# A two-layer decoder trunk: gather parts placed between the gate quarters of the first expert pair, expert totals counted later, normalization in two halves

### Which function is being tuned?

```python
mix = jnp.einsum('bsm,md->bsd', jnp.concatenate([y_sb, y_ret, y_dsa], axis=-1), w_o[l])
x = layer_norm(DEEPNORM_ALPHA * x + mix, ln1_g[l], ln1_b[l])
# grouped_moe: the router picks two of 16 experts for each token
hg = jnp.einsum('bsd,edf->bsef', x, w_gate)
hu = jnp.einsum('bsd,edf->bsef', x, w_up)
act = jax.nn.silu(hg) * hu * gates[..., None].astype(x.dtype)
ffn = jnp.einsum('bsef,efd->bsd', act, w_down)
x = layer_norm(DEEPNORM_ALPHA * x + ffn, ln2_g[l], ln2_b[l])
```

### Which lines change?

Gather parts 0 and 1 of the first pair stand ahead of gate quarter 0, the counts of tokens per expert behind them, part 2 ahead of quarter 1, and part 3 ahead of quarter 2. Each normalization of a tile is two instructions of 1024 columns; the transposes of a tile wait for one half at a time. The values of the semaphore `normed` are doubled to fit.

```diff
--- before.py
+++ after.py
@@ -846,10 +846,10 @@
                 def transpose_x(i, t):
                     for f in range(t * KT // 4, (t + 1) * KT // 4):
                         k = f % (KT // 4) * 4
-                        if k == 0:
-                            pe.wait_ge(normed, l * (2 * TILES) + (i * TILES + t + 1))
-                            if i == 0:
-                                pe.wait_ge(x_in[t], 16)
+                        if k == 0 and i == 0:
+                            pe.wait_ge(x_in[t], 16)
+                        if k in (0, KT // 2):
+                            pe.wait_ge(normed, l * (4 * TILES) + (2 * (i * TILES + t) + (1 if k == 0 else 2)))
                         if f >= BANKS:
                             wait_xt(pe, l, i, f - BANKS, f - BANKS)
                         for j in range(4):
@@ -1056,9 +1056,12 @@
                 pe.wait_ge(slot_in, l * 16 + 16)
                 mm(pb[2][:, 0:2 * N_EXPERTS], strict, c1, start=True, stop=False)
                 mm(pb[2][:, N_EXPERTS:2 * N_EXPERTS], ones, c1[:, 0, :], start=False, stop=True).then_inc(counted, 1)
-                for t in range(TILES):
-                    last = mm(pb[1][:, 0:N_EXPERTS], ones, c1[:, t, :], start=(t == 0), stop=(t == TILES - 1))
-                last.then_inc(counted, 1)
+
+                def totals():
+
+                    for t in range(TILES):
+                        last = mm(pb[1][:, 0:N_EXPERTS], ones, c1[:, t, :], start=(t == 0), stop=(t == TILES - 1))
+                    last.then_inc(counted, 1)
 
 
                 def fill(n):
@@ -1102,6 +1105,12 @@
                             wait_added(j - 2, 2, t)
                         for q in range(CHUNK_UNITS):
                             if j == 0 and bank is gate_bank:
+                                if q == 0:
+                                    fill(0)
+                                    fill(1)
+                                    totals()
+                                elif q + 1 < PER_WINDOW:
+                                    fill(q + 1)
                                 wait_copied(pe, l, q)
                             wait_unit(pe, l, u)
                             wait_unit(pe, l, u + 1)
@@ -1166,8 +1175,6 @@
                             combine(j, c)
 
 
-                for n in range(PER_WINDOW):
-                    fill(n)
                 front(0)
                 for n in range(PER_WINDOW, GATE_FILLS[1]):
                     fill(n)
@@ -1232,7 +1239,7 @@
         @block.vector
         def _(dve):
             links = [0]
-            dve.sem_inc(normed, TILES)
+            dve.sem_inc(normed, 2 * TILES)
 
             dve.memset(overs[:, :], 0.0)
             dve.memset(wr[:, KT * N_EXPERTS:(KT + 1) * N_EXPERTS], 0.0).then_inc(wr_clear, 1)
@@ -1271,8 +1278,10 @@
                     return dve.bn_aggr(mv[:, t, :], st[:, t, :, :].rearrange("p a b -> p (a b)"))
 
                 def normalize(v, t):
-                    dve.tensor_scalar(xs[:, t, :], v[:, t, :], mv[:, t, 0:1], rstd[:, t:t + 1],
-                                      ALU.subtract, ALU.mult).then_inc(normed, 1)
+                    for h in range(2):
+                        at, end = h * D_MODEL // 2, (h + 1) * D_MODEL // 2
+                        dve.tensor_scalar(xs[:, t, at:end], v[:, t, at:end], mv[:, t, 0:1], rstd[:, t:t + 1],
+                                          ALU.subtract, ALU.mult).then_inc(normed, 1)
 
                 def copy_xT(i, first, end):
 
@@ -1629,7 +1638,7 @@
 
 
             dve.wait_ge(lnp_in, DEPTH * 64 + 32)
-            dve.wait_ge(normed, DEPTH * 2 * TILES + TILES)
+            dve.wait_ge(normed, DEPTH * 4 * TILES + 2 * TILES)
             for t in range(TILES):
                 dve.tensor_tensor(xs[:, t, :], xs[:, t, :], ln_g, ALU.mult).then_inc(dve_link, 1)
                 dve.wait_ge(dve_link, DEPTH * DVE_LINKS + t + 1)
```

### What does the profiler show before the change?

The page is one execution under the profiler, slowest core; times in us unless marked ns, Lnnn a source line. Parts: engine busy times, 40 slices in busy tenths (PEclk is TensorE's granted clock), DMA queues, the critical chain, the costliest instruction groups (busy, mean ns, idle before and its releaser), DMA issues.

```text
span 2058.9 us, 20985 instructions
## 1 busy us (share of the span) xinstructions
PE 1936.7 (94%) x7744; PEld 926.1 (45%) x7745; DVE 422.1 (21%) x835; ACT 278.9 (14%) x549; POOL 110.2 (5%) x63
## 2 busy tenths in 40 slices
PE   7999999999899999999899999999999999999995
PEld 3545554444444443334254555544445334444331
DVE  0141100312421121212301411003124111212125
ACT  2111250100211110000111113301001101111000
POOL 3000003000300000000030000030003000000000
PEclk9999999999899999999999999999999999999998
DMA  9543333355499999999764333333645999999994
GB/s 345 178 140 117 127 107 131 115 186 191 162 420 421 421 421 421 420 422 421 324 241 148 123 123 123 123 123 123 244 147 231 421 421 421 421 421 421 421 421 179
DMA packets 78032, 555.16 MB, mean 270 GB/s; under 512 B 9536, under 2 KB 9920, under 8 KB 11488
## 3 DMA queue, kind: packets, MB, share of 16 engines
q1 hardware_dynamic: 74304, 538.08, 65.8%
q10 hardware_dynamic: 3136, 11.97, 1.5%
q0 software_dynamic: 480, 3.63, 0.4%
HBM read 551.55 MB, written 2.10 MB: 269 GB/s over the span
## 4 chain that ended last, share of the span: by engine, by line
issue 91%; POOL 5%; PE 2%; DMA 1%; DVE 1%; POOLq 0%; SPq 0%; DVEq 0%
POOL xs L596 2%; POOL xs L595 2%; PE pp L868 1%; DMA ring<-in_w_in 1%; POOL proj L618 0%; POOL yT L614 0%; PE pb L856 0%; POOL yT L616 0%; POOL yT L615 0%; DVE xs L1636 0%; DVE xs L1634 0%; DVE xs L1274 0%; POOL rstd L628 0%; SPq L493 0%; POOLq L589 0%
## 5 line engine op out<-in xcount | busy, mean ns | idle before, releaser
L868 PE MATMUL pp<-ring,xT 128*128 128x512 f32 (+1 forms) x1536 | 655.5, 583 | 7.7 <-DMA ring<-in_w_in 7.1
L868 PEld LDWEIGHTS pp<-ring,xT 128*128 128x128 f32 x1536 | 289.4, 192 | 327.4 <-issue 306.8
L1112 PE MATMUL pp<-ring,xT 128*64 128x512 f32 x1488 | 372.3, 594 | 5.9 <-DMA ring<-in_w_up 5.8
L1112 PEld LDWEIGHTS pp<-ring,xT 128*64 128x64 f32 x1488 | 120.6, 137 | 218.2 <-issue 216.6
L1157 PE MATMUL pb<-ring,ra 128*64 128x512 f32 x720 | 180.0, 596 | 25.4 <-DMA ring<-in_w_down 21.5
L881 PE MATMUL pp<-ring,yT 128*128 128x512 f32 x384 | 167.6, 599 | 9.3 <-ACT yT L733 6.7
L1559 DVE TENSOR_TENSOR yT<-yT,pp 128x512 f32<-128x512 f32 x128 | 87.6, 687 | 376.7 <-PE pp L1144 376.7
L1088 PEld LDWEIGHTS pb<-proj,xs 128*128 128x128 f32 x1024 | 120.0, 197 | 21.3 <-issue 21.1
L1112 PE MATMUL pp<-proj,xT 128*64 128x512 f32 x368 | 128.3, 594 | 0.2 <-DMA kvup<-in_w_up 0.2
L1088 PE MATMUL pb<-proj,xs 128*128 128x128 f32 x1024 | 125.4, 283 | 0.0
L881 PEld LDWEIGHTS pp<-ring,yT 128*128 128x128 f32 x384 | 73.4, 192 | 101.0 <-issue 97.9
(11 more groups left out here) (225 smaller groups left out, 1170.8 us busy)
## 6 DMA issues: line engine op xcount, KB each, us to landing
ring<-in_w_up SPq DMA_DIRECT2D x96, 1024.0 KB, 14.0
ring<-in_w_gate SPq DMA_DIRECT2D x90, 1024.0 KB, 21.0
ring<-in_w_down SPq DMA_DIRECT2D x90, 1024.0 KB, 18.7
ring<-in_w_in SPq DMA_DIRECT2D x88, 1024.0 KB, 4.7
ring<-in_w_o SPq DMA_DIRECT2D x32, 1024.0 KB, 4.7
proj<-in_w_gate SPq DMA_DIRECT2D x26, 1024.0 KB, 20.9
proj<-in_w_down SPq DMA_DIRECT2D x26, 1024.0 KB, 18.4
proj<-in_w_up SPq DMA_DIRECT2D x20, 1024.0 KB, 13.6
```

Source lines behind the costliest of these rows:

```text
L868: last = mm(pp[2 * (c % 2) + t][:, 0:w], xT[:, k, t * P:(t + 1) * P], w_slice(u, kk, w), start=(k == 0), stop=(k == KT - 1))
L1112: last = mm(bank[rows, :], x[:, k, rows], w_slice(u + side, kk), start=(k == 0), stop=(k == KT - 1))
```

### How long did it take before?

| | before |
|---|---|
| median of 3 runs | 2065.84 us |
| lowest to highest | 2062.99 to 2067.25 us |
| the profiled execution, its own time | 2061.21 us |
| its span in the profile | 2058.9 us |
| TensorE matmul busy | 1936.7 us (94%) |
| VectorE busy | 422.1 us (21%) |
| ScalarE busy | 278.9 us (14%) |
| GpSimd busy | 110.2 us (5%) |
| mean TensorE clock granted | 0.984 of full |

### What happened to the run time?

Run time stayed within half a per cent, down by 0.34%.

The change made the kernel faster: 2057.05 us, the median of 17 runs (2052.65 to 2057.86), against 2065.38 us for the kernel before in the same runs (2058.56 to 2070.93). The ratio is 0.9966, with a 95% interval of 0.9957 to 0.9975, so about 7.0 us are gone (5.2 to 8.9). This ratio isn't the quotient of the two medians, which lie 8.3 us apart; their quotient, 0.9960, is inside the interval too. The profiled execution took 2056.75 us, with a span of 2054.4 us; the profiled one before, 2061.21 us, was among the shorter of its kernel.

A forecast was written before the change was run, and what follows sets the result against it. The prediction took the expert stages as bound by weight loads at 421 GB/s. Gains of 0.8 (stream lead), 1.2 and 0.6 (transposes), less 0.1 (extra instructions), made 2.5 us: 2063.3 us, within 2060.3 to 2066.2.

The forecast's parts named there:

- What bounds the stage: Expert stages: they run at the weight loads' rate, 421 GB/s; the change gains what it takes off the stream's start.
- How much earlier the stream starts: Expert stage, layer 0: first gate quarter starts near 544.8 instead of 547.81; three pairs of units in about 2.5 us earlier.
- The totals: Expert stage: 1.01 us hidden in the wait for the 0/1 matrix would cost about 0.5 us openly behind the gather.
- That the lead would be lost at the next release: Weight stream: 16 units last to about 593.0, next release comes at 592.1; only 0.4 us stays per layer, rest a gap.
- 0.4 + 0.6 us for each: Each layer: 0.4 us kept from the earlier stream, plus 0.6 us from transposes starting earlier.
- The halved normalization: Transposes start half of 1.35 us earlier: 0.6 us per layer, 0.6 at second layer's start, less 0.1 at the end.
- The way to a slower time: GpSimd's four passes start some 8 us later, end near 574, delay the second pair's gather: about 2071 us; slower, chance 0.05.
- the opposite surprise: Both layers' expert stages: the 2.5 us of lead last, giving 2059.5 us; faster by over 0.2%, chance 0.22.

### Why was the forecast too small?

The forecast was 2063.3 us, 2.5 us less than before; the change took off about 7.0 us (a ratio of 0.9966, 0.9957 to 0.9975). The main cause of the gain is the earlier start of the stream of weight loads in each expert stage: by 2.9 us in layer 0 and 2.4 us in layer 1 of the profiled executions, of which the whole reached the end of the layer (3.3 and 2.3 us less from the last output-projection group to the last combining matmuls). This start was the mechanism that the forecast named. It then gave most of it back in a gap that doesn't exist.

- **What bounds the stage: right.** The expert stage runs at the rate of its loads, 421 GB/s in both kernels, and a lead of the stream is a lead of the layer. TensorE's own way isn't what became shorter: measured from the last output-projection group, the second pair's front started at 73.2 us instead of 73.0. That the early release is what counts is shown by holding back the release of the first quarter's two places alone, with the same instructions on TensorE in the same order: the first load of layer 0 was issued at 551.24 us instead of 545.95, and the kernel took 2067.40 us, a ratio to the kernel before of 1.0018 (1.0008 to 1.0028), 10.7 us above the ratio of the full change.

- **How much earlier the stream starts: about right.** The forecast had the first gate quarter start at 544.8 us and three pairs of units in 2.5 us earlier, without what the halved normalization adds. The quarter started at 542.27. Of the 5.5 us since 547.81, 1.5 are a shift of the execution that was there ahead of the expert stage, so about 4 belong to the change, 0.5 of them to the halved normalization. That is half a microsecond more than forecast. The two gather parts took 5.32 us. The granted clock has a part in this that the forecast hadn't counted: from 540 to 545 us it was 1.00 where it had been 0.73, so some of the work ran at 2.4 GHz where it had run partly at 1.2. How large that part is isn't shown, as the work stands elsewhere in that stretch. The stream lost 1.2 us of its lead again in two gaps between the quarters (1.3 in layer 1). Net of the shift the effective start moved from 553.2 to 548.8, by 2.9 us, and in layer 1 by 2.4 us; without the halved normalization's 0.5 that is 2.4 and 1.9 us against the forecast's 2.5.

- **The totals: right.** Behind the gather they took 0.52 us at full clock; 0.5 was forecast. TensorE waited 0.85 us for the 0/1 matrix in the place where they had stood.

- **That the lead would be lost at the next release: wrong, and the step that failed.** The forecast let the stream consist of the 16 units that the first front releases, 39.9 us, and so end at 593.0 us before, only 0.9 us after the next release could start new transfers. It kept 0.4 us of the lead in each layer, 0.8 us in all; with the new order of gather parts and totals alone, and the normalization in one piece, the kernel had a ratio of 0.9980 (0.9968 to 0.9991), about 4.1 us. Two more transfers of 1 MB are in that stretch, the next normalization's gain and bias rows, which ScalarE issues. The trace of the kernel before has them 7 us ahead of the supposed end of the stream:

```profile
585.77 0.34 ACTq L803 DMA_DIRECT2D proj<-in_in_g  x1
586.20 0.39 ACTq L804 DMA_DIRECT2D proj<-in_in_b  x1
```

With them the stream is 18 x 2.49 = 44.8 us long and ends at 598.0, 5.9 us after the restart at 592.1. After the change it ends at 548.8 + 44.8 = 593.6, still behind 590.8, where the next release could restart it (585.52 + 3.60 + 1.65). So the whole lead stays. Two runs show it. With those two transfers moved to the middle of the expert stage, the full change had a dip of 2.1 us in the stream near 590 us, and one as large in layer 1, and took 2061.03 us, a ratio of 0.9992 (0.9981 to 1.0003) instead of 0.9966; its layers were 1.8 and 2.1 us longer than with the full change. The kernel before, with the same move, had no dip and a ratio of 0.9999 (0.9988 to 1.0011). The forecast's arithmetic was sound for a stream that didn't exist: 2063.3 us of 2065.84 is a ratio of 0.9988, which lies inside the interval of the full change with those transfers out of the way. For the stream as it was, a list of the transfers in that stretch by every issuing engine would have put it right. The Trainium skill, "DMA: Bandwidth & Descriptors", section "Issuing engines are not separate DMA queues", states that transfers started by different engines run on the same 16 DMA engines and interleave. The two runs agree: 2 MB issued by ScalarE filled what would have been a gap in the sync engine's stream, 2.1 us long when they were moved.

- **In each layer** the expert stage from the last output-projection group to the last combining matmuls became 3.3 us (layer 0) and 2.3 us (layer 1) shorter, 5.7 us together; the forecast had 0.4 + 0.6 us for each.

- **The halved normalization: right in kind.** TensorE's wait in front of the second tile went from 3.88 to 3.35 us and the one at the start of layer 1 from 7.18 to 6.80; 0.6 us was forecast for each. The half takes 0.81 us, not half of 1.35, so 1.35 - 0.81 = 0.54 us is all that can be had in one place. At the very end the four halves take 2.98 us instead of 2.60. By the rows that is 0.5 + 0.5 + 0.4 - 0.4 = 1.0 us, where 1.7 was forecast. With the halves alone the ratio was 0.9987 (0.9975 to 0.9999), about 2.7 us; whether there is more in it than the 1.0 us that the rows show stays open, since the interval reaches from 0.2 to 5.1 us.

- **The way to a slower time, and the opposite surprise.** The slower way was GpSimd's four passes ending too late for the second pair's gather. They began only 5.6 us later than before, not 8, and ended at 572.0 us, and the gather began at 574.15 without a wait. The opposite surprise, named with 2059.5 us, was that the lead of 2.5 us lasts in both layers; that is what happened. By the forecast's own terms it is worth 5.0 + 1.7 = 6.7 us, or 2059.1 us; the ratio says 7.0 us (5.2 to 8.9). The measured median lies lower still, and the runs don't divide the rest.

What stays open is the exact size of the parts: their intervals are about 2 us to either side.

### What carries over to other kernels?

Where a stage is bound by one unbroken stream of loads, the work ahead of the stage's first release of a buffer is worth more than the same work anywhere behind it: move what isn't needed for that release behind it, even if the engine's total stays the same. Before an early start of such a stream is written off as lost at the next refill, count all traffic in the stretch, whichever engine issues it, and lay its end against the next release. A transfer that isn't urgent can serve as filling there, and moving it elsewhere can then cost time although the bytes are the same.

### What did the runs show of the hardware?

- Between the release that lets a load into idle DMA engines and full rate, the core lost 1.65 us of transfer in the kernel after (87 GB/s of 421 in the 2.08 us behind the release, layer 0) and 1.70 us in the kernel before (139 GB/s in 2.54 us).
- VectorE's normalize instruction on 1024 columns took 0.81 us where the one on 2048 took 1.35 us. By a straight line through these two, an estimate, 0.27 us of either doesn't depend on the columns (2 x 0.81 - 1.35). Four that followed one another took 2.98 us in all, not 4 x 0.81 = 3.24.
- With the totals' 1.01 us out of the wait ahead of the gather, the granted clock was not lower but higher from 540 to 545 us of layer 0, 1.00 against 0.73; as the gather had begun at 536.66 us instead of 538.33, part of this is the shift. In the run with the gather parts alone the two parts of layer 1 took 6.75 us where the full change had 5.26, and in the kernel before the four parts took 9.55 us in layer 0 and 8.84 in layer 1. So when the clock rises varies from execution to execution and from layer to layer, and it isn't shown to be an effect of the order.
